# Even-layer mixer rewritten to time order, loads reordered, and later norm sums in an eight-core decoder trunk

## The diff under test

X block 1 is loaded behind two weight tiles and block 2 and later behind seven; the first weight tile is not held back for block 0. The first FFN part goes through four tiles and two blocks at a time, and the squares of block 1 move from GpSimd to ScalarE and VectorE. States are loaded ahead of their use into places of their own (STP, UCS, STSC), and each quarter of the GLU output is read back as soon as it is stored. The GLU write goes in runs within a phase. The pooling result is written in time order into HID, and the convolution half, read back in phase order, is turned to time order by copies on GpSimd and ScalarE, so that the output product and the addition to X have contiguous columns. The LayerNorm's operations stand together after the first eight output products, whose additions go by ScalarE and GpSimd. Norm sums come at 5 instead of 2 us in the even output and 8 instead of 3 us in the embedding stage, and a stage's leading order takes the last two blocks later. The diff is without most of its unchanged lines.

```diff
@@ -386,10 +386,13 @@
     YCAT = alloc("ycat", [128, 8, TCOLS], BF16, at=z0)
-    PA = alloc("pa", [128, 4, 8, ROWC], BF16, at=z0)
+    STP = alloc("stp", [128, 4, 15 * NS], F32, at=z0)
     UC = alloc("uc", [128, CG, UCC], BF16, at=z1)
-    assert z1 + CG * UCC * 2 <= z3
-    YS = alloc("ys", [128, 4, 8, ROWC], BF16, at=z1)
+    ucs_off = z1 + CG * UCC * 2
+    UCS = alloc("ucs", [128, CG, 4 * NS], BF16, at=ucs_off)
+    assert ucs_off + CG * 4 * NS * 2 <= z3
+    STSC = alloc("stsc", [128, 8, 2 * NS], F32, at=z2)
+    YS = [alloc(f"ys{j}", [128, 8, ROWC], BF16, at=h_off + j * 8 * ROWC * 4) for j in range(4)]
     YST = [alloc("yst0", [128, 8, ROWC], BF16, at=z2), alloc("yst1", [128, 8, ROWC], BF16, at=z3)]
@@ -406,7 +409,7 @@
     ZTAIL = alloc("ztail", [128, 8, 2], F32)
-    O_DP = alloc("o_dp", [128, 4, 32], F32)
+    STP0 = alloc("stp0", [128, 15 * NS], F32)
     NPB = 3
@@ -504,6 +507,10 @@
+    def mm_split(ps_ap, pairs):
+        for i, pr in enumerate(pairs):
+            mm_group(ps_ap, [pr], start=(i == 0), stop=(i == len(pairs) - 1))
+
     def dma(eng, out, in_, sem, total=None, extra=()):
@@ -538,8 +545,8 @@
-        def fill(self):
-            while self.pos < len(wtiles):
+        def fill(self, upto=10 ** 6):
+            while self.pos < min(upto, len(wtiles)):
                 key, n = wtiles[self.pos]
@@ -551,7 +558,7 @@
                 self.nd += 1
-                extra = list(self.gate) if self.pos > 1 else []
+                extra = list(self.gate)
                 if s in self.last:
@@ -618,32 +625,49 @@
     def lead_order(nt, lead=2):
-        out = [(t, b) for t in range(lead) for b in range(NB - 1)]
+        out = [(t, b) for t in range(lead) for b in range(NB - 2)]
+        out += [(t, NB - 2) for t in range(lead)]
         out += [(t, NB - 1) for t in range(lead)]
+    def load_x(b, gate=(), sems=None):
+        c0, n = BLOCKS[b]
+        pairs = [(X[:, c, c0:c0 + n], d_xT[:, c, c0:c0 + n]) for c in range(8)]
+        if sems is None:
+            return dma_group("sp", pairs, f"xsem{b}", extra=gate)
+        for c, (o_, i_) in enumerate(pairs):
+            tk = dma("sp", o_, i_, f"{sems}_{c}", extra=gate)
+        return tk
+
     dma("sp", PAR[:, :], d_par[:, :], "psem")
-    for c in range(8):
-        x0_tk = dma("sp", X[:, c, 0:512], d_xT[:, c, 0:512], f"x0_{c}")
-    W.gate = (x0_tk,)
+    x0_tk = load_x(0, sems="x0")
     dve_memset(ONES[:, :], 1.0)
     dve_memset(ZTAIL[:, :, :], 0.0)
+    W.fill(1)
+    W.gate = (x0_tk,)
+    W.fill(2)
+    x1_tk = load_x(1, gate=(W.tk[("gu", 0, 0, 1)],), sems="x1")
+    W.gate = (x1_tk,)
     W.fill()
     W.gate = ()
-    for c in range(8):
-        if c % 2 == 0:
-            square(H, c, 0)
-        else:
-            dve_tt(H[:, c, 0:512], X[:, c, 0:512], X[:, c, 0:512], ALU.mult)
+    load_x(2, gate=(W.tk[("gu", 0, 0, 6)],))
+    load_x(3)
+    load_x(4)
+
+    def squares_two(b):
+        c0, n = BLOCKS[b]
+        for c in range(8):
+            if c % 2 == 0:
+                square(H, c, b)
+            else:
+                dve_tt(H[:, c, c0:c0 + n], X[:, c, c0:c0 + n], X[:, c, c0:c0 + n], ALU.mult)
+
+    squares_two(0)
     push_norm(0, "norm_ffn00", H, delay=0.0)
-    for b in range(1, NB):
-        c0, n = BLOCKS[b]
-        dma_group("sp", [(X[:, c, c0:c0 + n], d_xT[:, c, c0:c0 + n]) for c in range(8)], f"xsem{b}",
-                  extra=(W.tk[("gu", 0, 0, 3)],) if b == 1 else ())
-    for b in range(1, NB):
+    for b in range(2, NB):
         c0, n = BLOCKS[b]
@@ -651,6 +675,9 @@
     def late_loads():
+        dma("sp", STP[:, 1:4, :], d_stp[:, 1:4, :], "stsem1")
+        dma("sp", STP0[:, :], d_stp[:, 0, :], "stsem2")
+        dma("pool", UCS[:, :, :], d_stdc[:, :, :], "stsem3")
         dma("pool", CVW[:, :, :], d_cvw[:, :, :], "cvsem")
@@ -695,9 +722,9 @@
             if first and pi == 0:
-                lead = 6
-                order = [(t, b) for b in range(NB) for t in range(lead)]
-                order += [(t, b) for t in range(lead, nt) for b in range(NB)]
+                order = [(t, b) for b in range(2) for t in range(4)]
+                order += [(t, b) for b in range(2) for t in range(4, nt)]
+                order += [(t, b) for t in range(nt) for b in range(2, NB)]
             elif pi == 0:
@@ -708,13 +735,17 @@
                 pg, pu = bank(), bank()
-                mm_group(pg[:, 0:n], [(wt[:, k, 0:128], H[:, k, c0:c0 + n]) for k in range(8)])
+                (mm_split if first and oi == 0 else mm_group)(
+                    pg[:, 0:n], [(wt[:, k, 0:128], H[:, k, c0:c0 + n]) for k in range(8)])
                 mm_group(pu[:, 0:n], [(wt[:, k, 128:256], H[:, k, c0:c0 + n]) for k in range(8)])
                 dve_tt(HID[:, t, c0:c0 + n], pu[:, 0:n], sg[:, 0:n], ALU.mult)
-                if first and pi == 0 and t == 2 and b + 1 < NB:
-                    push_norm(b + 1, next_first, H, delay=0.0)
+                if first and pi == 0:
+                    if oi == 1:
+                        squares_two(1)
+                    for b_ in {2: (1,), 11: (2,), 15: (3, 4)}.get(oi, ()):
+                        push_norm(b_, next_first, H, delay=0.0)
                 tick(3)
@@ -791,12 +822,14 @@
                 s0 = c0 // 8
-                dst = US[j][:, :, s0:s0 + 64].rearrange("p q s -> p s q")
-                i0 = th[:, 0:n].rearrange("p (s q) -> p s q", q=8)
-                i1 = vh[:, 0:n].rearrange("p (s q) -> p s q", q=8)
+                dst = US[j][:, :, s0:s0 + 64]
+                i0 = th[:, 0:n].rearrange("p (s q) -> p q s", q=8)
+                i1 = vh[:, 0:n].rearrange("p (s q) -> p q s", q=8)
             dve_stt(dst, i0, 1.0, i1, ALU.add, ALU.mult)
             if b == SB - 1:
-                dve_stt(O_DP[:, j, 0:30], th[:, n - 30:n], 1.0, vh[:, n - 30:n], ALU.add, ALU.mult)
+                ud = scratch()
+                dve_stt(ud[:, 0:30], th[:, n - 30:n], 1.0, vh[:, n - 30:n], ALU.add, ALU.mult)
+                dma("sp", d_o_dp[:, j, :], ud[:, 0:30], f"odp{j}")
             dvt[0] = max(dvt[0], pet[0]) + 0.8
@@ -810,7 +843,7 @@
             if is_s:
-                dma("sp", xe[:, 0:P], d_stp[:, c, :], f"sp{c}")
+                dve_copy(xe[:, 0:P], STP[:, c, :] if c else STP0[:, :])
             else:
@@ -846,16 +879,10 @@
                 mm_group(pq[:, 0:n], [(wpp[:, c * 128:(c + 1) * 128], po[:, 0:n])])
-                if b == SB:
-                    dst = PA[:, c, :, NSTEP:ROWC]
-                    src = pq[:, 0:n].rearrange("p (q s) -> p q s", q=8)
-                else:
-                    s0 = c0 // 8
-                    dst = PA[:, c, :, s0:s0 + 64].rearrange("p q s -> p s q")
-                    src = pq[:, 0:n].rearrange("p (s q) -> p s q", q=8)
-                act(dst, src, AF.Copy, scale=pcol("pool_scale", c))
+                act(HID[:, c, c0:c0 + n], pq[:, 0:n], AF.Copy, scale=pcol("pool_scale", c))
                 S.label = lab
+        ucv = d_u.rearrange("(g c) q s -> (c q) g s", c=16)
         for oi, (t, b) in enumerate(order):
@@ -872,14 +899,9 @@
                     tk = dma("sp", d_u[j * 128:(j + 1) * 128, :, :], US[j][:, :, :], f"us{j}")
-                    us_tk[j] = tk
-        ucv = d_u.rearrange("(g c) q s -> (c q) g s", c=16)
-        for j in range(4):
-            g0 = 8 * j
-            dve_memset(UC[:, g0:g0 + 8, 0:4], 0.0)
-            dma("sp", UC[:, g0:g0 + 8, 4:4 + ROWC], ucv[:, g0:g0 + 8, :], f"uc{j}", extra=(us_tk[j],))
-            dma("pool", UC[:, g0:g0 + 8, 4 + ROWC:UCC], d_stdc[:, g0:g0 + 8, :], f"ud{j}")
-        dma("sp", d_o_dp[:, :, :], O_DP[:, :, 0:30], "odp")
+                    g0 = 8 * j
+                    dve_memset(UC[:, g0:g0 + 8, 0:4], 0.0)
+                    dma("sp", UC[:, g0:g0 + 8, 4:4 + ROWC], ucv[:, g0:g0 + 8, :], f"uc{j}", extra=(tk,))
         dma("sp", d_o_pp[:, :, :], PTAIL[:, :, 0:15], "opp")
@@ -895,9 +917,8 @@
                 items.append((pb[:, 0:NSTEP], w[:, d, :], UC[:, cg, d:d + NSTEP], False, False))
-                o_ = 4 + ROWC + NS * d
-                items.append((pb[:, NSTEP:ROWC], w[:, d, :], UC[:, cg, o_:o_ + NS], False, d == 3))
-            mm_multi(items, [w[:, :, :], UC[:, cg, :]], [pb[:, 0:ROWC]])
+                items.append((pb[:, NSTEP:ROWC], w[:, d, :], UCS[:, cg, NS * d:NS * d + NS], False, d == 3))
+            mm_multi(items, [w[:, :, :], UC[:, cg, :], UCS[:, cg, :]], [pb[:, 0:ROWC]])
             act(V[:, cg, :], pb[:, 0:ROWC], AF.Identity, bias=pcol("dw_bias", cg))
@@ -943,53 +964,73 @@
         def ln_sub(j, eng):
-            tt(eng, vj(j), vj(j), mub, ALU.subtract)
+            if eng == "pool":
+                for g in range(8 * j, 8 * j + 8, 2):
+                    tt(eng, V[:, g:g + 2, :], V[:, g:g + 2, :], mub[:, 0:2, :], ALU.subtract)
+            else:
+                tt(eng, vj(j), vj(j), mub, ALU.subtract)
             tk = dma("sp", ysv[:, 8 * j:8 * j + 8, :], YST[j % 2][:, :, :], f"yst{j}")
```

(81 more changed lines are left out.)

## The computation

```python
x = x + 0.5 * swiglu(rmsnorm(x, norm_ffn[i, 0]), w_ffn_gate_up[i, 0], w_ffn_down[i, 0])
h = rmsnorm(x, norm_mix[i])
# even layer: pooling (windows 2, 4, 8, 16) beside GLU -> conv -> LayerNorm -> swish
proj = h @ w_in
xa, va, ga = proj[..., :512], proj[..., 512:1024], proj[..., 1024:]
pooled, new_pool = causal_multiscale_pool(xa, pool_prefix, start)
pa = einsum('bsgc,gcd->bsgd', pooled, pool_proj) * pool_scale
u = va * sigmoid(ga)
conv, new_dw = causal_depthwise_conv(u, dw_prefix, dw_weight)        # width 31
yb = silu(layernorm(conv + dw_bias, dw_ln_gain, dw_ln_bias))
mix = concatenate([pa, yb], axis=-1) @ w_out
# odd layer: gb, gc, xv = split(h @ w_in); mix = (gb * conv3(gc * xv)) @ w_out
x = x + mix
x = x + 0.5 * swiglu(rmsnorm(x, norm_ffn[i, 1]), w_ffn_gate_up[i, 1], w_ffn_down[i, 1])
gate = sigmoid(rmsnorm(x, norm_ple[i]) @ w_ple_gate[i])
x = x + gate * rmsnorm(p[i] @ w_ple_proj[i], norm_ple_proj[i])
# after both layers: y = rmsnorm(x, norm_final); states are outputs as well
```

## The kernel as it stood

| | |
|---|---|
| time, median of 3 runs | 2839.6 us |
| the profiled execution's own time | 2835.76 us |
| its span (slowest core) | 2834.2 us (cores 2819.0 to 2834.2) |
| TensorE busy | 2644.0 us, 93% |
| VectorE busy | 1182.1 us, 42% |
| ScalarE busy | 735.9 us, 26% |
| GpSimd busy | 279.1 us, 10% |
| mean granted TensorE clock, by core | 0.968 to 0.973 |

### One profiled run, no edit

How to read it: one execution, slowest core, us unless ns; L and a number is a source line. 1 busy time by engine, 2 the same in 40 slices (tenths; PEclk the granted TensorE clock), 3 DMA queues, 4 the chain that set the end, 5 groups by cost and what they waited for, 6 DMA issues and landing times.

```text
span 2834.2 us, 34662 instructions; the slowest of 8 cores (2819.0 to 2834.2 us)
## 1 busy us (share of the span) xinstructions
PE 2644.0 (93%) x14264; PEld 1283.1 (45%) x14264; DVE 1182.1 (42%) x1978; ACT 735.9 (26%) x1255; POOL 279.1 (10%) x396
## 2 busy tenths in 40 slices
PE   3999999976779999999889999999999999999986
PEld 1454444433434544444344444444444444444433
DVE  2432232684982342326532323227566325232454
ACT  1311101444532111014541011124223311101354
POOL 3110000001300000000330000000000000000033
PEclk8999999988989999999999999999999999999998
DMA  8042221125204222121122122211220321222112
GB/s 200 2 68 34 37 36 27 25 52 86 78 1 83 38 36 36 26 50 20 22 54 45 30 42 39 38 25 23 47 47 16 53 45 29 35 34 38 30 38 97
DMA packets 67166, 124.92 MB, mean 44 GB/s; under 512 B 13888, under 2 KB 34624, under 8 KB 67008
## 3 DMA queue, kind: packets, MB, share of 16 engines
q0 software_dynamic: 39008, 92.36, 20.2%
q1 hardware_dynamic: 28000, 30.36, 3.6%
HBM read 200.90 MB, written 15.08 MB: 76 GB/s over the span
## 4 chain that ended last, share of the span: by engine, by line
PE 84%; DVE 8%; DMA 3%; ACT 2%; POOL 1%; issue 1%; SPq 0%; DVEq 0%; POOLq 0%; ACTq 0%
PE ps L492 84%; DVE h L471 2%; DVE x L464 2%; DMA x<-xT 1%; DVE scr L464 1%; POOL x L464 1%; ACT scr L455 1%; DVE us L471 1%; DVE scr L471 1%; DVE x L471 1%; DVE v L464 1%; ACT L455 0%; DMA ring<-wts 0%; DMA uc<-u_pm 0%; DMA scr<-st_sc 0%
## 5 line engine op out<-in xcount | busy, mean ns | idle before, releaser
L492 PE MATMUL ps<-h,ring 128*128 128x512 bf16 (+1 forms) x9120 | 1711.9, 349 | 16.2 <-DVE h L471 9.4
L492 PEld LDWEIGHTS ps<-h,ring 128*128 128x128 bf16 x9120 | 823.4, 99 | 887.5 <-issue 26.6
L455 ACT ACTIVATE scr<-ps 128x512 f32<-128x512 f32 (+1 forms) x665 | 353.0, 536 | 1553.7 <-PE ps L492 1528.8
L464 DVE TENSOR_TENSOR hid<-ps,scr 128x512 bf16<-128x512 f32 (+1 forms) x440 | 269.0, 611 | 990.3 <-PE ps L492 984.3
L492 PE MATMUL ps<-hid,ring 128*128 128x512 bf16 (+1 forms) x3520 | 653.5, 347 | 0.0
L492 PEld LDWEIGHTS ps<-hid,ring 128*128 128x128 bf16 x3520 | 316.7, 98 | 335.0
L471 DVE SCALAR_TENSOR_TENSOR x<-ps,x 128x512 f32<-128x512 f32 (+1 forms) x480 | 282.1, 607 | 261.8 <-PE ps L492 261.2
L508 POOL DMA_DIRECT2D ring<-wts x237 | 126.1, 538 | 2333.0 <-PE ps L492 2314.4
L471 DVE SCALAR_TENSOR_TENSOR h<-x,par,nrs 128x512 bf16<-128x512 f32 (+1 forms) x320 | 215.2, 714 | 134.7 <-ACT nrs L455 131.9
L455 ACT ACTIVATE h<-x 128x512 bf16<-128x512 f32 (+1 forms) x244 | 134.2, 565 | 224.7 <-DVE x L471 127.6
L492 PE MATMUL ps<-h,ones 128*128 128x512 bf16 (+1 forms) x280 | 65.7, 383 | 58.9 <-POOL h L464 20.9
(11 more groups left out here) (67 smaller groups left out, 705.6 us busy)
## 6 DMA issues: line engine op xcount, KB each, us to landing
ring<-wts POOLq DMA_DIRECT2D x96, 512.0 KB, 5.3
ring<-wts POOLq DMA_DIRECT2D x68, 256.0 KB, 4.7
ring<-wts POOLq DMA_DIRECT2D x64, 224.0 KB, 4.2
x<-xT SPq DMA_DIRECT2D x32, 256.0 KB, 11.6
yT<-x SPq DMA_DIRECT2D x32, 256.0 KB, 2.2
ring<-wts POOLq DMA_DIRECT2D x8, 768.0 KB, 6.5
u_pm<-us SPq DMA_DIRECT2D x4, 544.0 KB, 4.3
uc<-u_pm SPq DMA_DIRECT2D x4, 544.0 KB, 14.1
```

The costliest lines, as they stand in the source:

```text
L455: S.op("act", lambda e: e.activation(out=out, in_=in_, func=func, **kw), reads=rd, writes=[out])
L464: S.op(eng, lambda e: e.tensor_tensor(out=out, in0=in0, in1=in1, op=op), reads=[in0, in1], writes=[out])
L492: ins = e.matmul(ps_ap, l, r, start=st, stop=sp)
```

## Measured

Run time went down by 1.6%.

The changed kernel takes 2796.85 us (median of 4 runs) against 2841.38 us for the kernel before on the same chip; the ratio is 0.9838, with a 95% interval of 0.9805 to 0.9871. That is 44.5 us or 1.6% faster, about half of the 84 us that were forecast, and above the range; the forecast had put 0.82 on more than 2%.

The account below looks back on a forecast made before the run. The prediction took TensorE, busy 93% of the span, as the bound and counted its remaining waits: 16 + 24 + 28 + 24 - 8 = 84 us, so 2839.6 - 84 = 2756 us, range 2724 to 2790.

Parts of the forecast that it names:

- embedding stages: Embedding stages: norms 5 us later find work to fill nearly all of nine waits for squares, 38.5 us; gain 28 us.
- start: Start: block 1 loaded behind two weight tiles, squared on ScalarE and VectorE, against a 20.9 us wait; gain 16 us.
- the convolution's loads: Ahead of the convolution: early state load and reads back leave only the last read back late; gain 24 us.
- even output: Even output: plain VectorE additions and later norms take 24 of 34.1 us of waits, against 8 us of new wait.
- The new wait: Even output: layer norm awaits GpSimd's second subtraction behind eight additions, 9 us; TensorE runs out of banks, waits some 8 us.
- The strongest way to the other side: Even output: 16 copies back at 2.46 us, 39 us on two engines, plus slower start: 2850 us; slower had chance 0.02.

## Review

### Why the prediction was wrong, and what of it held

**What the outcome comes from.** The kernel got 44.5 us faster, 2841.4 to 2796.9 us, almost all of it in the two mixers. By stretches of the two profiles (means over the cores) the even projection with the wait ahead of the convolution gave 16.2 us, convolution and even output 21.2 us, of which the second FFN took back 4.2 us, and the odd input 9.4 us. The main cause of the shortfall is that the largest single term of the forecast, 28 us in the embedding stages, came to nothing: those stages got 5.1 us longer (2.4 and 2.7 us). Forecast against measured, by term: start 16 and 1.1 us; the convolution's loads 24 and 19.2 us (16.2 ahead of it and 3.0 within it); embedding stages 28 and -5.1 us; even output 16 and 14.0 us (the other 18.2 of the 21.2 us, less 4.2); the odd mixer, without a term, 9.4 us.

**The embedding stages: the step that failed.** The forecast read 38.5 us in nine waits for squares and took it that a delay raised from 3 to 8 us would put the norm sums behind other work. It never looked at who else decides the place of a sum. Every block of the embedding stage begins by emptying the queue of pending norms up to its own index, so the sum of block b-1 was written at the start of block b whatever its delay. With 3 put back for 8, one of the ten norm sums in TensorE's list stands elsewhere, that of the small block of layer 0. The waits were 39.6 us after. With the queue no longer emptied there, and the same delay of 8 us, these waits vanished and the kernel took 2765 us, some 30 us less: the size of the term was right, the change just did not do it. The 28 us had counted waits alone, though, and the gain is made otherwise: in the place of the 40.0 us of waits for squares came 28.6 us of short ones for VectorE's tiles (8.7 us before, on the same core). Of the two stages' gain of 34.5 us, a part is the clock: the granted clock there rose from 0.88 and 0.85 to 0.95 once the pauses were short, with the products' busy time down from 187.3 to 172.7 us on one core.

**The start: the second step that failed.** The forecast took the end of a wait of 20.9 us for a gain of 16 us. The wait did end, but the first part of the FFN ended 1.1 us earlier, and with the new start alone on the old kernel 2.2 us earlier. These are the windows of the slowest core, up to there and of the first 60 us (us, busy time of PE, PEld, DVE, ACT, POOL, granted clock, DMA share, GB/s; PE is TensorE, PEld its weight loads, DVE VectorE, ACT ScalarE, POOL GpSimd), first before and then after in each pair:

```profile
0.00:181.06 181.06, 132.84 (x681) 62.26 (x682) 56.26 (x103) 42.14 (x64) 41.00 (x55) 0.92 0.48 100
0.00:179.99 179.99, 139.85 (x681) 63.38 (x681) 53.82 (x107) 44.24 (x68) 29.38 (x47) 0.92 0.47 95
0.00:60.00 60.00, 15.84 (x56) 6.05 (x56) 11.08 (x35) 9.38 (x12) 11.16 (x19) 0.82 0.88 189
0.00:60.00 60.00, 27.56 (x87) 9.68 (x88) 19.56 (x48) 14.57 (x20) 4.62 (x12) 0.85 0.79 155
```

TensorE's idle time fell by only 8.1 us (181.06 - 132.84 = 48.2 to 179.99 - 139.85 = 40.1 us), as TensorE now waits 6.8 us for a weight tile held behind block 1, and 4.75, 4.76 and 2.94 us for norms whose sums stand just ahead of their use. Busy time for the same 681 products rose by 7.0 us: in the first 60 us, with a granted clock of 0.85 (0.82 before), it now ran 87 products instead of 56. A group of 32 there took 11.2 us where 32 of the same shape in the even output took 7.1 us. The forecast also had the first weight tile newly sharing the channel with block 0, and the description of the change names it too; the kernel before did not hold that tile back either, so it was no change.

**The convolution's loads: the wait right, its worth less.** Forecast 24 us, by early loads; the stretch gave 16.2 us, and 3.0 us more came within the convolution (3.5 us on the slowest core, where its granted clock rose from 0.91 to 1.00). The wait did go, 21.1 us as mean over the cores, but TensorE's busy time in the stretch rose by 3.3 us and its other waits there, most of them for the pooling's tiles, by 1.6 us. With the loads issued late again, but the state still in a tile of its own, the wait was 15.6 us on the slowest core and the stretch 130.0 us as mean: about half of the 16.2 us is early issue (8.5 us). The other half (7.7 us) fits the state's load no longer standing behind the read back, where it added 8.02 us to the chain; that was not tested alone, and the cheaper writes of the GLU output lie in the same half.

**The even output: near in sum, by luck, as its parts were mis-sized.** Forecast 24 - 8 = 16 us; 18.2 - 4.2 = 14.0 us came. The new wait, put at 8 us, was 20.2 us. The forecast let GpSimd's second subtraction wait for eight additions of 1.12 us, a mean that counts small ones of 128 columns in, and gave the subtraction itself no time. The eight took 16.36 us: three beside VectorE's float32 work 3.44 us each, the others 1.26 us; the subtraction took 5.19 us more, and VectorE idled 11.2 us for it. With that subtraction put ahead of the additions, the stretch got 10 us shorter, TensorE's wait fell to 11.8 us, and the kernel took 2780 to 2781 us. The gain beside that wait was larger than the 24 us of the forecast, as the output got 18.2 us shorter in spite of it: additions of 0.62 instead of 0.86 us, and later norm sums, which alone are worth 9.1 us there, 3.0 of them given back in the next FFN. What the other 1.2 of the 4.2 us are is not shown.

**What had no term.** The odd mixer's state, loaded once ahead of time, saved 9.4 us: with the load put back into the loop the stretch took 562.4 us, 561.8 us before the change and 552.4 us after it. The chain of waits of the kernel before had shown that load (start, us, what), and the forecast passed over it:

```profile
2000.80 11.51 DMA scr<-st_sc
```

**The strongest way to the other side** was copies back to time order at 2.46 us a piece, the price of ScalarE's scattered write. They took 1.12 us on ScalarE and 1.10 us on GpSimd, where one of eight took 3.31 us beside an operation of VectorE: with the scattered side being read instead of written, a piece on ScalarE costs less than half.

### What to carry to other kernels

Before a wait is counted as gained by a changed delay or priority, read every rule that can place the operation; a barrier later in the code overrules the number, and the list of instructions tells it before any run. A wait that goes away at the start is worth only what the next arrival leaves of it: write down what TensorE would wait for next, and at what clock it would run meanwhile. When work moves to GpSimd beside VectorE, cost it at the durations it has beside VectorE, count the last operation of the row too, and keep whatever VectorE's queue needs at the head of GpSimd's.

### What the runs showed of the hardware

GpSimd and VectorE hold each other up when both work on float32 tiles in SBUF. GpSimd's four pieces of a subtraction took 5.19 us with VectorE idle and 9.94 us where VectorE worked on v beside the later ones. The single instructions show more than these sums. In the changed kernel, GpSimd's additions beside VectorE's work on v (the LayerNorm's tile), that work, and GpSimd's next additions with VectorE idle; then, in the kernel before, VectorE's work on v with GpSimd idle (duration in ns min/median/max, then first and last start):

```profile
L467 POOL TENSOR_TENSOR x<-x,scr x3: 3442/3444/3447, 718.5 to 725.3; 128x512 f32<-128x512 f32 x3
L467 DVE TENSOR_TENSOR v<-v,nrs x3: 3371/3473/3489, 717.4 to 724.3; 128x2176 f32<-128x2176 f32 x3
L467 POOL TENSOR_TENSOR x<-x,scr x4: 1257/1258/1259, 728.8 to 732.4; 128x512 f32<-128x512 f32 x4
L464 DVE TENSOR_TENSOR v<-v,scr x5: 2424/2427/2460, 744.7 to 766.0; 128x2176 f32<-128x2176 f32 x5
```

The two times alone, 1.26 and 2.43 us, make 3.7 us together, and side by side each instruction took 3.4 to 3.5 us: the two engines all but took turns, one instruction at a time. VectorE's additions with one operand from PSUM did not suffer: while GpSimd added, in the experiment with its subtraction put first, they took 0.67 us each (15 in 9.25 us), and GpSimd's additions 1.28 to 1.29 us.

The Trainium skill, "SBUF — State Buffer", section "Who interferes with whom", says that a VectorE instruction with two SBUF inputs contends with a GpSimd instruction that reads SBUF, and one with at most one SBUF input does not (outside the modes in which VectorE uses two ports). The traces agree on both (3.44 against 1.26 us; 0.67 us). The section calls the shared ports an exclusive lock, and says for VectorE's two-port modes that the other engine is blocked for the whole instruction; the durations above fit that for two float32 inputs as well.

On ScalarE, a write scattered by 544 bytes between neighbours costs more than a read scattered so: the write of 512 columns took 2.46 us, and 0.69 us in runs (float32 from PSUM in both), while the copy that reads bf16 from SBUF at 544 bytes and writes in runs took 1.12 us. VectorE's GLU write of 512 columns went from 2.35 to 1.08 us when it was turned to runs and the scatter moved to its float32 inputs, 32 bytes apart.
